# Relative-position bias by a diagonal read from DRAM, in place of flip products on TensorE

## The edit

The bias rows are stored twice, once plain and once with the window's band added, and each of them once for every one of 128 partitions. The scratch tensor in DRAM grows from 8 x 512 to 2 x 8 x 128 x 512 floats. The reads start at element 127 and go from one partition to the next with a stride of 511 elements, so that row p is read from distance index 127 - p on, and they put the values straight into `bias`. The even layer's read moves from SyncE's queue at the start of the stage to ScalarE's queue behind the squares of the norms; the odd layer's stays on SyncE's, behind the positions. The flip matrix, the flip products, their copies and additions and the semaphores between them are gone; idle turns stand in their places.

```diff
-    ("time", SEQ), ("band", SPAN), ("onehot", WIDE), ("inv_freq", 1),
+    ("time", SEQ), ("band", WIDE), ("onehot", WIDE), ("inv_freq", 1),
...
 class EvenBeside:
     def on_sync(self, sp):
-        source = bass.AP(tensor=self.scratch.tensor, offset=0, ap=[[1, P], [WIDE, 8], [1, SPAN]])
-        sp.dma_start(self.falling.rearrange("p (h j) -> p h j", h=8), source).then_inc(self.fallen, 16)
+        pass
...
     def on_tensor(self, pe):
...
-                for h in range(2 * (turn - 3), 2 * (turn - 3) + 2):
-                    if h >= 2:
-                        pe.wait_ge(self.biased, h - 1)
-                    nc.tensor.matmul(self.banks[:, h % 2, 0:SPAN], k.const("flip"), self.falling[:, h * SPAN:(h + 1) * SPAN],
-                                     start=True, stop=True).then_inc(self.flipped, 1)
...
     def on_scalar(self, act):
...
+        act.wait_ge(self.x_out, 32)
+        act.wait_ge(self.narrowed, 1)
+        act.dma_start(self.bias.rearrange("p (h j) -> p h j", h=8), rows_by_distance(self.scratch, 0)).then_inc(self.bias_here, 16)
         yield
         norms.inverse.on_scalar(act)
...
     def on_vector(self, dve):
...
-        for h in range(8):
-            dve.wait_ge(self.flipped, h + 1)
-            v.tensor_copy(self.bias[:, h * SPAN:(h + 1) * SPAN], self.banks[:, h % 2, 0:SPAN]).then_inc(self.biased, 1)
-            if h == 3:
-                dve.wait_ge(self.narrowed, 2)
-                for t in range(TILES):
-                    v.tensor_scalar(self.ba[:, t], got[:, t * 32:(t + 1) * 32], self.col[:, t:t + 1], None,
-                                    ALU.mult).then_inc(self.ba_made, 1)
-            if h == 7:
-                norms.average(dve)
-            if h % 2 == 1:
-                yield
+        yield
+        dve.wait_ge(self.narrowed, 2)
+        for t in range(TILES):
+            v.tensor_scalar(self.ba[:, t], got[:, t * 32:(t + 1) * 32], self.col[:, t:t + 1], None,
+                            ALU.mult).then_inc(self.ba_made, 1)
+        yield from idle(2)
+        norms.average(dve)
+        yield
         norms.invert(dve)
...
         yield from self.mem.on_vector(dve)
+        dve.wait_ge(self.bias_here, 16)
         yield from self.diff.on_vector(dve)
...
 class BiasRowsBeside:
     def on_scalar(self, act):
         yield from idle(16)
         act.wait_ge(self.copied, 1)
-        act.dma_start(self.scratch, self.rows[:]).then_inc(self.stored, 16)
+        for n in range(2):
+            act.dma_start(self.scratch[n], self.rows[:, n].unsqueeze(1).to_broadcast([8, P, WIDE])).then_inc(self.stored, 16)
         yield
         act.wait_ge(self.dotted, 1)
         self.k.nc.scalar.activation(self.dots[:], self.dots[:], ACT.Exp).then_inc(self.raised, 1)
         yield from idle(16)
-        act.wait_ge(self.stored, 16)
+        act.wait_ge(self.stored, 32)
...
     def on_vector(self, dve):
-        v.tensor_copy(self.rows[:], self.banks[0:8, 0]).then_inc(self.copied, 1)
+        v.tensor_copy(self.rows[:, 0], self.banks[0:8, 0])
+        v.tensor_tensor(self.rows[:, 1], k.const("band")[0:8], self.banks[0:8, 0], ALU.add).then_inc(self.copied, 1)
...
+def rows_by_distance(rows, n):
+
+    return bass.AP(tensor=rows.tensor, offset=n * 8 * P * WIDE + P - 1, ap=[[WIDE - 1, P], [P * WIDE, 8], [1, SPAN]])
...
 def even_layer(k, ring, rest):
-    scratch = nc.dram_tensor("bias_rows", (8, WIDE), F32, kind="Internal").ap()
+    scratch = nc.dram_tensor("bias_rows", (2, 8, P, WIDE), F32, kind="Internal").ap()
...
 class OddBeside:
     def on_sync(self, sp):
...
-        source = bass.AP(tensor=k.bias_rows.tensor, offset=0, ap=[[1, P], [WIDE, 8], [1, SPAN]])
-        sp.dma_start(self.falling.rearrange("p (h j) -> p h j", h=8), source).then_inc(self.here, 16)
         sp.dma_start(self.pos[:], k.args["positions"]).then_inc(self.here, 16)
+        sp.dma_start(self.bias[:].rearrange("p (h j) -> p h j", h=8), rows_by_distance(k.bias_rows, 1)).then_inc(self.bias_here, 16)
...
     def on_tensor(self, pe):
-        for h in range(8):
-            if h >= 2:
-                pe.wait_ge(self.biased, h - 1)
-            nc.tensor.matmul(self.banks[:, h % 2, 0:SPAN], k.const("flip"), self.falling[:, h * SPAN:(h + 1) * SPAN],
-                             start=True, stop=True).then_inc(self.flipped, 1)
-            if h % 2 == 1:
-                yield
+        yield from idle(4)
...
     def on_vector(self, dve):
-        dve.wait_ge(self.here, 64)
+        dve.wait_ge(self.here, 48)
...
-        for h in range(8):
-            dve.wait_ge(self.flipped, h + 1)
-            v.tensor_tensor(self.bias[:, h * SPAN:(h + 1) * SPAN], k.const("band"), self.banks[:, h % 2, 0:SPAN],
-                            ALU.add).then_inc(self.biased, 1)
-            if h % 2 == 1:
-                yield
+        yield from idle(4)
...
+        dve.wait_ge(self.bias_here, 16)
         yield from self.banded.on_vector(dve)
```

More of the change, by code:

```diff
@@ L76 @@
 CONSTS = [
-    ("ident", P), ("ones", P), ("ones64", P), ("rot", P), ("flip", P), ("ones_lo", P), ("ones_hi", P),
-    ("time", SEQ), ("band", SPAN), ("onehot", WIDE), ("inv_freq", 1),
+    ("ident", P), ("ones", P), ("ones64", P), ("rot", P), ("ones_lo", P), ("ones_hi", P),
+    ("time", SEQ), ("band", WIDE), ("onehot", WIDE), ("inv_freq", 1),
     ("upto", 2 * P), ("before", 2 * P), ("round", 1),
@@ L1919, in __init__ @@
         self.mem_k, mem_v = proj[:, 24:28], proj[:, 28:32].rearrange("p (t a) f -> p t (a f)", t=TILES)
-        self.falling = proj[:, 12:24].rearrange("p c t -> p (c t)")
         self.bias, self.raw = k.x[:, 0:12].rearrange("p c t -> p (c t)"), k.x[:, 12:16]
@@ L1942, in __init__ @@
             s.sem(x) for x in ("weighed", "stood", "upright", "narrowed", "ba_made"))
-        self.fallen, self.flipped, self.biased = s.sem("fallen"), s.sem("flipped"), s.sem("bias_made")
+        self.bias_here = s.sem("bias_here")
         self.conv_step, self.convolved, self.gates_open = s.sem("conv_step"), s.sem("convolved"), s.sem("gates_open")
     def on_sync(self, sp):
-        source = bass.AP(tensor=self.scratch.tensor, offset=0, ap=[[1, P], [WIDE, 8], [1, SPAN]])
-        sp.dma_start(self.falling.rearrange("p (h j) -> p h j", h=8), source).then_inc(self.fallen, 16)
+        pass
     def place(self, dve, n, out):
@@ L2015, in on_tensor @@
         yield from idle(2)
-        pe.wait_ge(self.biased, 8)
+        pe.wait_ge(self.upright, 1)
         for g in range(0, 12, 2):
@@ L2099, in on_vector @@
         yield
-        dve.wait_ge(self.biased, 8)
         for g in range(0, 12, 2):
@@ L2835, in __init__ @@
         self.banks = s.ps("beside", [P, 4, WIDE])
-        self.table, self.rows = s.sb("table", [BUCKETS, 8]), s.sb("rows", [8, WIDE])
+        self.table, self.rows = s.sb("table", [BUCKETS, 8]), s.sb("rows", [8, 2, WIDE])
         self.prod, self.dots = s.sb("prod", [P, 2, 64]), s.sb("dots", [P, 2])
@@ L3719, in __init__ @@
         self.taken = taken
-        self.falling = proj[:, 8:20].rearrange("p c t -> p (c t)")
         self.narrow_w = proj[:, 24:32].rearrange("p c t -> p (c t)").rearrange("p (c n) -> p c n", n=P)
@@ L3740, in __init__ @@
             s.sem(x) for x in ("here", "weighed", "narrowed", "kr_made", "kr_scaled", "turned", "kr_rotated"))
-        self.flipped, self.biased, self.angled, self.waved, self.stood, self.valued = (
-            s.sem(x) for x in ("flipped", "bias_made", "angled", "waved", "stood", "valued"))
+        self.bias_here, self.angled, self.waved, self.stood, self.valued = (
+            s.sem(x) for x in ("bias_here", "angled", "waved", "stood", "valued"))
         self.step, self.q_turned, self.q_rotated = s.sem("side_step"), s.sem("q_turned"), s.sem("q_rotated")
@@ L4097, in shape_constants @@
         "rot": (p // 64 == f // 64) * ((p % 64 == f % 64 - 32) * 1.0 - (p % 64 == f % 64 + 32) * 1.0),
-        "flip": p + f == P - 1,
         "ones_lo": (p < 64) * np.ones((1, P)),
@@ L4102, in shape_constants @@
         "time": np.arange(SEQ)[None, :] + 0 * p,
-        "band": np.where(np.abs(np.arange(SPAN)[None, :] - P - p) <= WINDOW, 0.0, FAR),
+        "band": np.where(np.abs(np.arange(WIDE)[None, :] - (SEQ - 1)) <= WINDOW, 0.0, FAR),
         "inv_freq": (np.float32(10000.0) ** (-np.arange(ROPE_HALF, dtype=np.float32) / ROPE_HALF))[np.arange(P) % ROPE_HALF][:, None],
```

## What the kernel has to compute

```python
def t5_bucket(rel):            # rel = key - query, to one of 32 buckets
    ...
# even layer, differential attention
bias = rel_table[t5_bucket(key_idx[None, :] - q_idx[:, None])].transpose(2, 0, 1)
s = jnp.einsum('bqhcd,bkhd->bchqk', qblk, k) * scale + bias[None, None]
p = jax.nn.softmax(s, axis=-1)
# odd layer, window attention: the same bias, and keys with |key - query| > 128 left out
```

## Where the time went without the edit

| | |
|---|---|
| time, median of 3 runs | 3630.75 us (3627.2 to 3631.88) |
| span of the profiled execution | 3630.5 us |
| TensorE busy | 3219.1 us, 89% |
| VectorE busy | 2143.0 us, 59% |
| ScalarE busy | 1133.9 us, 31% |
| read from HBM, written | 874.59 MB, 6.31 MB |

### One profiled run, no edit

One profiled execution on the slowest core, in us unless ns is written; L12 is line 12 of the kernel. 1 busy time (PEld: TensorE's weight loads), 2 busy tenths in 40 slices (PEclk: granted clock), 3 DMA queues, 4 the chain that ended last, 5 costly groups with the idle time before them and its releaser, 6 DMA issues. The chain is left out here.

```text
span 3630.5 us, 48966 instructions
## 1 busy us (share of the span) xinstructions
PE 3219.1 (89%) x19720; PEld 2455.5 (68%) x19720; DVE 2143.0 (59%) x3268; ACT 1133.9 (31%) x1839; POOL 729.7 (20%) x623
## 2 busy tenths in 40 slices
PE   8999889998787788888887789999997898998999
PEld 8984589996232244334333238989997798998889
DVE  5599865447555555555555546446967555554554
ACT  4373444342121011110111104333444344343443
POOL 1012000005545444444444530000000000000000
PEclk9999999999999999999999999999998899998999
DMA  6544345358999999999999994553440055443344
GB/s 232 179 156 136 125 142 166 129 192 358 420 420 420 420 419 419 419 419 419 420 420 420 420 385 155 185 207 108 134 134 2 2 175 175 140 131 125 116 134 163
DMA packets 173720, 884.01 MB, mean 243 GB/s; under 512 B 24632, under 2 KB 27192, under 8 KB 106432
## 3 DMA queue, kind: packets, MB, share of 16 engines
q0 software_dynamic: 75888, 546.87, 36.4%
q1 hardware_dynamic: 97600, 334.08, 27.8%
q10 hardware_dynamic: 16, 0.02, 0.0%
HBM read 874.59 MB, written 6.31 MB: 243 GB/s over the span
## 5 line engine op out<-in xcount | busy, mean ns | idle before, releaser
L394 DVE TENSOR_TENSOR held_trailing<-weight_ring,held_leading 128x1024 fp32r<-128x1024 f32 x440 | 537.4, 1227 | 471.1 <-ACT held_leading L389 468.3
L389 ACT ACTIVATE held_leading<-weight_ring 128x1024 fp32r<-128x1024 f32 x440 | 464.0, 1058 | 751.4 <-PE lin_in_acc L560 239.9
L2592 PE MATMUL gather_banks<-one_store,gather_spread 128*128 128x512 f32 x1120 | 516.3, 606 | 148.4 <-DMA one_store<-in_peer_v,gather_index 148.4
L2747 DVE SCALAR_TENSOR_TENSOR one_store<-one_store,gather_inv_col,gather_hn 128x2048 f32<-128x2048 f32 x140 | 329.1, 2351 | 315.1 <-DMA one_store<-in_peer_u,gather_index 315.1
L2592 PEld LDWEIGHTS gather_banks<-one_store,gather_spread 128*128 128x128 f32 x1120 | 206.3, 192 | 450.6 <-issue 408.6
L2592 PE MATMUL gather_banks<-gather_expert_rows,gather_spread 128*128 128x512 f32 x896 | 412.6, 606 | 105.5 <-DMA gather_expert_rows<-in_peer_v,gather_index 105.5
L2747 DVE SCALAR_TENSOR_TENSOR gather_expert_rows<-gather_expert_rows,gather_inv_col,gather_hn 128x2048 f32<-128x2048 f32 x116 | 272.6, 2350 | 251.1 <-DMA gather_expert_rows<-in_peer_u,gather_index 251.1
L2592 PEld LDWEIGHTS gather_banks<-gather_expert_rows,gather_spread 128*128 128x128 f32 x896 | 165.1, 192 | 343.9 <-issue 311.7
L2523 POOL DMA_INDIRECT one_store<-in_peer_u,gather_index x140 | 220.3, 1573 | 430.6 <-PE gather_banks L2592 308.2
L2667 ACT ACTIVATE gather_spread<-consts,gather_coef 128x128 f32<-128x128 f32 x252 | 83.7, 392 | 657.6 <-DVE gather_coef L2685 467.3
L560 PE MATMUL lin_out_acc<-lin_out_parts,held_leading 128*128 128x256 f32 x1280 | 234.2, 286 | 12.3 <-DVE held_trailing L394 6.5
(11 more groups left out here) (734 smaller groups left out, 6398.0 us busy)
## 6 DMA issues: line engine op xcount, KB each, us to landing
weight_ring<-in_w_in SPq DMA_DIRECT2D x176, 512.0 KB, 3.5
weight_ring<-in_w_out SPq DMA_DIRECT2D x112, 512.0 KB, 3.5
weight_ring<-in_w_att SPq DMA_DIRECT2D x64, 512.0 KB, 3.9
weight_ring<-in_w_gate SPq DMA_DIRECT2D x40, 512.0 KB, 3.5
weight_ring<-in_w_key SPq DMA_DIRECT2D x32, 512.0 KB, 3.5
weight_ring<-in_w_value SPq DMA_DIRECT2D x32, 512.0 KB, 3.5
weight_ring<-in_w_query SPq DMA_DIRECT2D x32, 512.0 KB, 3.6
weight_ring<-in_w_o SPq DMA_DIRECT2D x32, 512.0 KB, 4.4
```

What stands on the lines that cost most here:

```text
L389: self.nc.scalar.activation(leading, x, ACT.Copy).then_inc(self.led, 1)
L394: return self.nc.vector.tensor_tensor(trailing, x, leading.bitcast(F32), ALU.subtract)
L2592: mm = nc.tensor.matmul(total[:, q], spread[:, turn_of[i] % spreads], row_at(n)[:, q * WIDE:(q + 1) * WIDE], start=pick == 0, stop=pick == ...
L2747: v.scalar_tensor_tensor(out=row_at(n), in0=row_at(n), scalar=inv[:, t:t + 1], in1=hn[:, t], op0=ALU.mult, op1=ALU.mult, accum_out=dots[:, ...
```

## Forecast, written ahead of the run

TensorE was taken as the limit in the two projections with flip products: 3630.75 - 10.2 (products removed) + 1.0 (stores 0.5, later norms 0.5) = 3621.5 us, between 3616 and 3629 us 8 times in 10.

## Measured

Change in run time: +0.77%.

The kernel after took 3658.79 us (median of 4, 3657.48 to 3659.98), the kernel before 3631.12 us (median of 4) in the runs beside it: a ratio of 1.0077 with a 95% interval of 1.0063 to 1.009. It is slower by 27.7 us, where 3621.5 us were forecast, 9 us less than before.

What follows compares the result with a forecast made beforehand.

Steps and rivals of the forecast that it cites:

- the price of the stores: Projection where rows are written: two 2 MB stores replace one of 16 KB, about 24 us beside the weights, counted 0.5 us.
- the ring: Weight tiles are asked for four pieces ahead, 11.5 us; landings, 3.9 us after issue, may double or triple before TensorE waits.
- The way to a slower kernel: Broadcast stores reading only eight partitions hold the DMA engines, weights come late: 25 us stall, 3645 us; slower: chance 0.09.
- The flip products' 10.2 us: Even and odd layers' projections: eight pairs of head products at 1.28 us of TensorE time each leave the chain, 10.2 us.
- the 5.1 counted: Odd layer's projection: its four of the eight pairs of head products removed, at 1.28 us of TensorE time each.
- The later average of the norms: Even layer: the average moves one turn later on VectorE, close to the turn where TensorE uses it; counted 0.5 us.

## Afterwards

### Why the prediction was wrong

The main cause: both stores read eight neighbouring SBUF partitions, 128 times each, and so moved only 48 GB/s. For 87 us their slow packets sat on eight of the sixteen DMA engines that also bring the weights. In that time the weights got 87 GB/s in place of 182, came late, and the projection in which the rows are stored took 237.6 us in place of 200.1. That is 37.5 us lost against 11.9 us gained in the two projections that lost their flip products, 25.6 us together; the spans of the two profiles differ by 25.2 us, the medians of the runs by 27.7.

- The step that failed is the price of the stores. It was put at 0.5 us, from a 1 MB store of the residual that landed in 6.1 us: 4 MB in about 24 us, beside which the ring could keep up. But the residual lies on 128 partitions and the rows on eight. The same 4.2 MB read from all 128 partitions lasted 19.4 us and the projection took 200.3 us, so the sum would have held for such a store. Added to the kernel before, the stores from eight neighbours cost 36.6 us by themselves.
- The slack of the ring (four pieces, 11.5 us, so that landings could double or triple) was no comfort against stores of that length. Here pieces landed 16.3 us after issue, four times the 3.9 us before, and from 2294 to 2342 us one came every 4.3 us on average against a use every 2.88 us: the deficit adds up.
- The way to a slower kernel was named: stores several times slower because they read only eight partitions, holding the DMA engines. It was priced at 25 us and given a chance of 0.09. The clue was in the diff: a source of eight partitions. The page "DMA: Bandwidth & Descriptors" of the Trainium skill, section "Rules for kernel authors", has the rule that an outermost dimension below 16 confines a DMA to at most that many engines. For the stores from ScalarE's queue the trace agrees: but for 0.05 us never more than eight of their packets ran at once. From GpSimd's queue it does not: up to sixteen ran at once, and the stores took 85 us all the same. So engines were not what limited the rate; with the eight source partitions four apart, and each store closed by eight small packets as before, the stores took 34.9 us and cost nothing.
- Nor was it, in the main, ScalarE standing still for 20 us at the second issue. With the second store issued only when the first had landed, no issue held ScalarE and 26.6 us were still lost. How the other 11 us divide stays open.
- The flip products' 10.2 us were right in kind: put back alone, into the kernel with the rows on 128 partitions, they cost 5.1 us in the even layer's projection and 3.5 us in the odd layer's, where the granted clock hands back 1.7 us near the end. In the changed kernel itself the odd layer gained only 1.6 us of the 5.1 counted: TensorE was at the lower clock level for 23.3 us of that projection against 16.7 us before, and half of the difference is 3.3 us.
- Not foreseen was the worth of a move that the prediction put no price on: the even layer's read went from the head of SyncE's queue, ahead of the weights, to a later place on ScalarE's. Putting such a read back into the kernel with the rows on 128 partitions cost 5.6 us in that projection, 2.3 us of it waiting and the rest a lower granted clock behind it. So the even layer's 10.3 us are its products and its read, about half each. That the 11.9 us gained in the two layers came near the 10.2 us forecast is partly luck: the read's unpriced gain stands in for what the odd layer did not give.
- The later average of the norms (0.5 us) cost nothing that shows: TensorE's waits in the even layer's projection are the same three as before (2.0, 1.9 and 0.5 us), and only the 1.8 us that went with the moved read are gone.

With the rows spread over 128 partitions the change does what it was forecast to do and more: 3617.03 and 3618.93 us in two sets of runs, against 3632.04 and 3631.24 before.

### What to carry to other kernels

Price a DMA by the partitions that it touches on the SBUF side, not by its bytes alone: a broadcast from a few neighbouring partitions ran here at 48 GB/s and, with nothing changed but a distance of four between them, at 120. The weights shared the DMA engines with these stores, so a store far off the critical path stopped TensorE where it kept the weights below the rate at which TensorE uses them for longer than the ring could bridge. How long the store lasts does not decide it: one of 34.9 us in packets of 0.084 us left the weights 176 GB/s and cost nothing, one of 43.4 us in packets of 0.29 us on sixteen engines left them 95 and cost 11 us. And ask what stands ahead of the weights in their own queue when a stage begins: a read of 1.5 MB there cost 5.6 us.

### What the runs showed of the hardware

- The rate of a store from SBUF goes by how far its source partitions are spread: eight neighbours 48 GB/s, eight two apart 95 and sixteen neighbours 97, eight four apart 120, all 128 partitions 216, for the same 4.19 MB. The packets of 2 KB took 0.293, 0.146, 0.292, 0.084 and 0.084 us (medians).
- Two slow stores at about one rate are not equal for a stream beside them: from sixteen neighbours (97 GB/s, packets of 0.29 us on sixteen engines) the weights got 95 GB/s and the projection lost 11 us, from eight partitions two apart (95 GB/s, packets of 0.146 us on eight) they got 128 GB/s and it lost 6 us.
- ScalarE's issue of a DMA is not always short when an earlier one is still running: the second of two stores held the queue 20.1 us, 10.4 us and 6.1 us for eight source partitions one, two and four apart, but 0.7 us or less from sixteen or 128 partitions, though the stores from sixteen lasted 43.4 us.
- The same store issued from GpSimd, of 1,024 packets of 4 KB and 1.11 us each, was worse for the weights than from ScalarE: a piece every 11.4 us in place of 4.3 on average, and 47 GB/s in place of 87.
